# Rotation tables on GpSimd's queue, and a shorter first wait: one change to a hybrid decoder layer on eight cores

## The diff under test

1. The wait in table_load goes, and with it SP's part in the tables. GpSimd loads the first pair after its last weight product, and each later pair right behind the sum that follows the last use of the old one (NEXT in place of TABLES). What DVE waits for before a rotation (rope_in0, rope_in1) is unchanged.
2. SP issues three constants, x of tile 0, the weight chunks 6 to 9, x of tile 1, bub, x of tile 2 and then the eleven others, which count on a semaphore of their own, consts2; bub has one too, bub_in. Waits for consts2 stand now where a late constant is first used: on TensorE ahead of the first scores, on ScalarE and DVE at step "dt"; DVE waits for bub_in at the first u_out. nsink is computed at step "dt".
3. ScalarE starts without a wait for constants, with a one-column Ln (warm). DVE multiplies all of the chunks 6 to 9, the first ahead of the first norm and the other three behind it; GpSimd begins with the chunks of winq.

```diff
         def project_u(t):
             if t == 0:
-                for ch in (6, 8):
-                    e.wait_ge(*at("w_vec", ch))
-                    e.wait_ge(*at("w_pool", ch + 1))
+                e.wait_ge(*end("w_vec"))
...
     def act(e):
-        e.wait_ge(*end("consts"))
-        e.wait_ge(*end("memo"))
+        e.wait_ge(*at("memo", "epst"))
+        e.activation(sst[2][:, 1:2], epst, AF.Ln).then_inc(*up("warm", "table"))
+        e.wait_ge(*at("warm", "table"))
...
-        for ch in (6, 8):
-            weight(ch, {6: 0, 8: 2}[ch])
+        weight(6, 0)
         norm(0)
+        for s in range(1, 4):
+            weight(6 + s, s)
...
     def pool(e):
         e.wait_ge(*end("consts"))
         for ch, s in WCH:
-            if ch in (6, 8):
+            if 6 <= ch < 10:
                 continue
...
+        table_load(e, 5, 0)
         for step, n in PLAN:
             if step == "job" and n[1] == "r":
...
                 e.tensor_tensor(dst, a, b, ALU.add).then_inc(*up("rope_add", (w, h, cj)))
+                if (w, h, cj) in NEXT:
+                    table_load(e, *NEXT[w, h, cj])
...
     def sp(e):
-        for dst, src in CONSTS[0:4]:
+        for dst, src in CONSTS[0:3]:
             e.dma_start(out=dst, in_=src).then_inc(*up("consts", "all", 16))
...
+        xload(0)
         for i in range(4):
             wload(i)
-        for t in range(3):
-            xload(t)
+        xload(1)
+        e.dma_start(out=bub, in_=bub_d).then_inc(*up("bub_in", "all", 16))
+        xload(2)
         for dst, src in CONSTS[4:]:
-            e.dma_start(out=dst, in_=src).then_inc(*up("consts", "all", 16))
+            e.dma_start(out=dst, in_=src).then_inc(*up("consts2", "all", 16))
         for t in range(3, NT):
...
-            if t in TABLES:
-                table_load(e, *TABLES[t])
             xload(t)
...
-    TABLES = {12: (5, 0), 25: (6, 0), 29: (6, 1), 33: (7, 0), 37: (7, 1)}
+    NEXT = {(5, 0, 3): (6, 0), (6, 0, 4): (6, 1), (6, 1, 4): (7, 0), (7, 0, 4): (7, 1)}
     def table_load(e, w, h):
         c0, num = rope_table(w, h)
-        if w > 5:
-            before = {(6, 0): (5, 0, 3), (6, 1): (6, 0, 4), (7, 0): (6, 1, 4), (7, 1): (7, 0, 4)}[w, h]
-            e.wait_ge(*at("rope_b", before))
         e.dma_start(out=rct[:, 0:num], in_=ropec_d[:, c0:c0 + num]).then_inc(*up("rope_in0", (w, h), 16))
         e.dma_start(out=rst[:, 0:num], in_=ropes_d[:, c0:c0 + num]).then_inc(*up("rope_in1", (w, h), 16))
```

More of the change, by code:

```diff
@@ L49, in last @@
         return 1 if self.known is None else self.known.n[name]
-SEMS = """consts memo w_in0 w_in1 w_in2 w_in3 w_in4 w_in5 w_vec w_pool x_in0 x_in1 x_in2 sq ln rstd hn hn_tp hnT u_acc u_out
+SEMS = """consts consts2 bub_in warm memo w_in0 w_in1 w_in2 w_in3 w_in4 w_in5 w_vec w_pool x_in0 x_in1 x_in2 sq ln rstd hn hn_tp hnT u_acc u_out
 z_tp z_act z_vec z_edge acc rope_in0 rope_in1 rope_a rope_b rope_add v_out v_tiles
@@ L568, in scores @@
             for k in range(4):
+                if n == 0 and k == 0:
+                    e.wait_ge(*end("consts2"))
                 if n == 0:
@@ L980, in dve @@
         e.wait_ge(*end("consts"))
-        e.tensor_scalar(nsink, sinkb, -1.0, None, ALU.mult).then_inc(*up("memo", "nsink"))
         def weight(ch, s):
@@ L996, in u_out @@
             e.wait_ge(*at("u_acc", t))
+            if t == 0:
+                e.wait_ge(*end("bub_in"))
             if s >= 2 and t % 8 == 0:
@@ L1039, in maxima @@
             e.wait_ge(*at("mx", n))
-            if n > 0:
-                e.wait_ge(*at("expo", (n - 1, 7)))
+            e.wait_ge(*at("expo", (n - 1, 7)) if n > 0 else at("memo", "nsink"))
             e.scalar_tensor_tensor(negm, mx, -0.125, nsink, ALU.mult, ALU.min).then_inc(*up("neg", n))
@@ L1205, in dve @@
                     value(*n[0:3])
+            if step_ == "step" and n == "dt":
+                e.wait_ge(*end("consts2"))
+                e.tensor_scalar(nsink, sinkb, -1.0, None, ALU.mult).then_inc(*up("memo", "nsink"))
             if step_ == "params":
@@ L1479, in wload @@
                 c0 = WCH[i - 6][0]
-                e.wait_ge(*at("w_vec" if c0 in (6, 8) else "w_pool", c0))
+                e.wait_ge(*at("w_vec" if 6 <= c0 < 10 else "w_pool", c0))
             e.dma_start(out=wst[s], in_=win[ch]).then_inc(*up(f"w_in{s}", ch, 16))
+        xload(0)
         for i in range(4):
             wload(i)
-        for t in range(3):
-            xload(t)
+        xload(1)
+        e.dma_start(out=bub, in_=bub_d).then_inc(*up("bub_in", "all", 16))
+        xload(2)
         for dst, src in CONSTS[4:]:
-            e.dma_start(out=dst, in_=src).then_inc(*up("consts", "all", 16))
+            e.dma_start(out=dst, in_=src).then_inc(*up("consts2", "all", 16))
         for t in range(3, NT):
```

## What the kernel has to compute

```python
def partial_rotary(x, pos):
    half = ROT_DIM // 2                       # 8 of 64 per head
    inv_freq = ROPE_THETA ** (-jnp.arange(half, dtype=jnp.float32) * 2.0 / ROT_DIM)
    ang = pos[:, None] * inv_freq[None, :]
    cos, sin = jnp.cos(ang)[None, :, None, :], jnp.sin(ang)[None, :, None, :]
    x1, x2 = x[..., :half], x[..., half:ROT_DIM]
    return jnp.concatenate([x1 * cos - x2 * sin, x2 * cos + x1 * sin, x[..., ROT_DIM:]], axis=-1)

# x: (2, 8192, 1024); per layer:
hn = rms_norm(h, ln1_g)
q, k, v, u = split(hn @ w_in + b_in)          # 512, 128, 128, 512 columns
attn = sliding_window_gqa(partial_rotary(q, pos), partial_rotary(k, pos), v, sinks)
y = gelu(s5_ssm(u, ...))
ssm = y * sigmoid(y @ w_glu + b_glu)
h = h + concat([rms_norm(attn, g_attn), rms_norm(ssm, g_ssm)]) @ w_out
h = h + conv_ffn(rms_norm(h, ln2_g), w_up, conv_w, conv_b, w_down)
return rms_norm(h, lnf_g)
```

## Baseline

| | |
|---|---|
| median of 3 runs | 1383.2 us (1381.93 to 1462.84) |
| the profiled execution | 1379.93 us, span 1378.4 us (core 6; the cores 1365.7 to 1378.4) |
| TensorE (PE) | 1013.6 us busy, 74%; granted clock 0.878 on core 6 |
| DVE, ScalarE, GpSimd | 911.0 us (66%), 658.4 us (48%), 327.4 us (24%) |
| chain that ended last | DVE 36%, PE 35%, issue 13%, DMA 6%, ACT 6% |
| in that chain: loads of x (DMA xt<-xw) | 4% |
| x loads | 64 of 512 KB, 4.1 us from issue to landing in the median |

### Profiler output for the unedited kernel

How to read it: one execution, slowest core, us unless ns; L and a number is a source line. 1 busy time by engine, 2 the same in 40 slices (tenths; PEclk the granted TensorE clock), 3 DMA queues, 4 the chain that set the end, 5 groups by cost and what they waited for, 6 DMA issues and landing times.

```text
span 1378.4 us, 20772 instructions; the slowest of 8 cores (1365.7 to 1378.4 us)
## 1 busy us (share of the span) xinstructions
PE 1013.6 (74%) x6004; PEld 504.4 (37%) x6004; DVE 911.0 (66%) x1425; ACT 658.4 (48%) x1317; POOL 327.4 (24%) x243
## 2 busy tenths in 40 slices
PE   1696678677778742332317896999999999969997
PEld 0353334334434431121101343554444444424443
DVE  2573366587988748878835596688888888833322
ACT  2784313356767844554155354555555555521111
POOL 1411333243330010000002000455545455410000
PEclk9998898888989985555558998899999999989999
DMA  5952211321111203213452164232222332123232
GB/s 161 313 177 87 77 47 33 92 74 33 48 46 63 68 26 49 51 11 61 107 166 65 57 239 180 92 123 106 93 92 92 113 117 92 62 77 122 92 123 92
DMA packets 47119, 131.65 MB, mean 96 GB/s; under 512 B 13832, under 2 KB 18568, under 8 KB 43792
## 3 DMA queue, kind: packets, MB, share of 16 engines
q1 hardware_dynamic: 47008, 130.32, 29.6%
HBM read 107.67 MB, written 20.99 MB: 93 GB/s over the span
## 4 chain that ended last, share of the span: by engine, by line
DVE 36%; PE 35%; issue 13%; DMA 6%; ACT 6%; SPq 2%; DVEq 1%; ACTq 0%; POOL 0%; POOLq 0%
PE psum L769 11%; DVE accg L1365 10%; DVE accv L1365 10%; PE psum L531 5%; PE psum L564 5%; DMA xt<-xw 4%; PE psum L727 3%; DVE mx L1038 2%; PE psum L759 2%; ACT hnb L781 1%; ACT hnT L795 1%; DMA gs<-Zp 1%; ACT pbf L802 1%; DVE xr L1338 1%; PE psum L518 1%
## 5 line engine op out<-in xcount | busy, mean ns | idle before, releaser
L759 PE MATMUL psum<-hn2T,wub 128*128 128x412 bf16 (+1 forms) x1760 | 336.8, 338 | 13.0 <-POOL wub L1435 9.6
L759 PEld LDWEIGHTS psum<-hn2T,wub 128*128 128x128 bf16 x1760 | 160.1, 97 | 189.5 <-issue 82.7
L1365 DVE SCALAR_TENSOR_TENSOR accg<-psum,cw_s,accg 128x410 f32<-128x410 f32 (+1 forms) x220 | 141.8, 645 | 46.5 <-DVE accv L1365 18.1
L531 PE MATMUL psum<-winu,hnT 128*128 128x512 bf16 x512 | 134.9, 411 | 41.1 <-ACT hnT L795 38.2
L769 PE MATMUL psum<-wdb,actT 128*128 128x512 bf16 x704 | 153.9, 382 | 12.8 <-POOL actT L1451 12.8
L1365 DVE SCALAR_TENSOR_TENSOR accv<-psum,cw_s,accv 128x410 f32<-128x410 f32 (+1 forms) x220 | 141.8, 645 | 32.1 <-DVE accg L1365 19.5
L1451 POOL TENSOR_TENSOR actT<-accg,accv 128x410 bf16<-128x410 f32 (+1 forms) x110 | 116.3, 1057 | 169.1 <-DVE accv L1365 161.7
L960 ACT ACTIVATE accg<-accg 128x410 f32<-128x410 f32 (+1 forms) x110 | 60.0, 545 | 146.8 <-DVE accg L1365 146.8
L781 ACT ACTIVATE hnb<-xt 128x1024 bf16<-128x1024 f32 x64 | 68.0, 1063 | 81.6 <-DMA xt<-xw 81.5
L769 PEld LDWEIGHTS psum<-wdb,actT 128*128 128x128 bf16 x704 | 69.2, 98 | 97.3 <-issue 15.6
L795 ACT ACTIVATE hnT<-psum 128x1024 bf16<-128x1024 bf16 x64 | 65.3, 1020 | 73.4 <-PE psum L518 72.9
(11 more groups left out here) (221 smaller groups left out, 1628.4 us busy)
## 6 DMA issues: line engine op xcount, KB each, us to landing
xt<-xw SPq DMA_DIRECT2D x64, 512.0 KB, 4.1
wus<-wup SPq DMA_DIRECT2D x22, 1024.0 KB, 6.6
wds<-wdown SPq DMA_DIRECT2D x22, 512.0 KB, 4.5
xr<-xo SPq DMA_DIRECT2D x16, 512.0 KB, 3.9
hs<-xr SPq DMA_DIRECT2D x16, 512.0 KB, 2.6
hr<-hs SPq DMA_DIRECT2D x16, 512.0 KB, 4.1
out<-ob SPq DMA_DIRECT2D x16, 512.0 KB, 2.9
wst<-win SPq DMA_DIRECT2D x15, 512.0 KB, 8.2
```

Of the source, the lines that this page charges most:

```text
L531: ins = e.matmul(ps[u_bank(t)], h[:, dc, t % 8, :], winu[:, dc, :], start=(dc == 0), stop=(dc == 7))
L759: ins = e.matmul(ps[(2 * k + gv) % 8][:, 0:n + 2], wub[fc % 2][:, dc, gv * 128:(gv + 1) * 128], hn2T[:, dc, t0:t0 + n + 2], start=(dc == 0 ...
L1365: e.scalar_tensor_tensor(a, ps[(2 * k + gv) % 8][:, 1 - i:n + 1 - i], cw3[:, ch, 1 - i:2 - i], a, ALU.mult, ALU.add).then_inc(*up("tap", ( ...
```

## Measured

New time over old: 0.9554, so faster.

| | before | after |
|---|---|---|
| median, same chip | 1381.9 us (1381.4 to 1383.2) | 1320.6 us (1319.4 to 1321.8) |
| ratio after to before | | 0.9554, 95% interval 0.9535 to 0.9573 |
| span of the profiled execution | 1378.4 us | 1319.8 us (cores 1312.3 to 1319.8) |

The change gains 4.5%, 61.4 us of the two medians; 60.7 was the sum and 1321 the forecast.

What follows compares the result with a forecast made beforehand. Bounds: TensorE's stops for x loads held behind the sync queue's table wait, and a hole in the opening's DMA stream. 53.0 + 10 - 2.3 = 60.7 off 1379.9 gave 1319.2, stated as 1321; range 1312 to 1344.

Steps and rivals of the forecast that it cites:

- the sum: The predicted gain over the whole kernel: 53.0 for stops plus 10 for the opening minus 2.3 for the new wait, 60.7 us.
- What bounds the kernel: Before about 290 us: TensorE stops for x loads held behind the sync queue's table wait; in the opening, the DMA stream.
- Stops, 53.0 us: Last two windows: TensorE's four stops of 10.4 to 12.0 us and the slow spells behind them go, 53.0 us together.
- New wait, minus 2.3: DVE's rotations wait 2.2, 2.1, 3.9 and 2.3 us for GpSimd's tables; only the fourth reaches the end, costing 2.3.
- The cover under that wait: TensorE stops only where a third rotation job needs the first one's bank: 4.8, 4.5, 3.1 and 4.2 us of slack.
- starved loads: Rival, chance 0.12: DVE shuts GpSimd out while it issues tables; pairs need 13.2 us, TensorE stops for 17.4: 1338.
- Opening, 10: Opening: Square of tile 3 starts at about 24.3 instead of 33.74 and the DMA hole closes, 10 us gained (7.5 to 12).
- DVE as the bound: Rival, chance 0.12: all DVE's table waits reach the end and each issue locks a product; gain 38, 1344.
- A stop that stays: Rival, chance 0.04: x is late for its buffer, not for the table; one remaining stop gives 13 us back, 1334.
- an opening that doesn't move: Rival, chance 0.08: the opening's DMA stream is only shifted in itself and the 10 us are lost, 1331.
- slower: Rival, chance 0.04: GpSimd loads so slow that, from 24 us per pair after the sum, the kernel is slower than before.

Runs made afterwards that it cites:

- e3: The changed kernel with the four later table pairs back on the sync queue, two x loads later than before the change: 1318.2 us, ratio 0.9556.
- e1: The kernel before with only the new table loads from GpSimd, its opening unchanged: 1327.1 us, ratio 0.9621.
- e8: The changed kernel; before each of the last four table pairs GpSimd loads the cosine table once more and waits for it: 1334.0 us, ratio 0.9676.
- e6: The changed kernel with the late constants issued ahead of x tile 7 instead of x tile 3: 1323.5 us, ratio 0.9597.
- e7: The changed kernel with the eleven winq chunks spread over tiles 5 to 17 instead of 5 to 15: 1318.0 us, ratio 0.9560.
- e12: e8 with GpSimd holding the first two sums behind each late pair until DVE's next norm is done: 1326.2 us, ratio 0.9628.
- e9: The changed kernel with two extra cosine-table loads by GpSimd before each of the last four pairs: 1344.0 us in the profiled execution, ratio 0.9754.

## Looking back

### Why the prediction was right, and where it was wrong

- *What bounds the kernel.* Right. With the wait off the x loads' way the four stops and slow spells go, in the change and in e3.
- *Stops, 53.0 us.* Right in size: e1 measures 52.2 (49.7 to 54.9) for the tables, the new wait included. The traces agree: ScalarE's copies hnT of tiles 20 and 40 stand 186.7 us apart before and 133.5 after, 53.2 less.
- *New wait, minus 2.3.* Wrong in size for the change. The pairs land 3.2 to 6.3 us after the sum where 4.7 was taken, near enough. The slowest lands at the first place, where two x loads were issued just before (105.24) and the DMA engines are busy for 0.81 of the stretch from 107.4 to 110.0 us; that the x loads would no longer burst beside the tables did not hold there. But DVE waits 4.07, 0.31, 1.58 and 0 instead of 2.2, 2.1, 3.9 and 2.3. From the second place on DVE gets there later than the working had it, which counted from TensorE's half job alone: at 142.0 it had just finished a norm, a u copy and a Zo copy. Nothing was to be deducted.
- *The cover under that wait.* This step failed: "It stops only where a third job needs the first one's bank". It holds at the first place only (7.49 us of waiting without a stop in e8). At the other three a norm that TensorE needs stands on DVE behind the rotations and the matrices' steps, and 4.71, 6.49 and 5.40 us of waiting cost TensorE 3.43, 3.29 (0.46, 1.09 and 1.74) and 5.06 (0.83 and 4.23). The forecast survived because the pairs came soon enough, and in that it was lucky; with pairs 3.6 us later the kernel is 17 us slower (e8), where the cover as counted left under 1 us to pay. The rival of starved loads, priced by that cover, was priced too low for the same reason.
- *Opening, 10.* Right in size: 9.2 beside the tables, 11.9 alone. Square of tile 3 at 23.56, forecast 24.3, and the hole is closed; that the DMA stream bounds the rest of the opening is not shown (e6, e7).
- *Starved loads.* Did not come about: no issue took more than 0.73 us, and while the slowest pair was under way, from 107.4 to 110.0 us, DVE was busy for 0.47 us only. (Its 17.4 us also counted a cover of 4.2 at the fourth place, which the forecast had given up.) The Trainium skill, SBUF — State Buffer, "A bandwidth-pool intuition that's wrong", tells of a load of about 0.62 us that took 3.1 beside a DVE instruction in a two-port mode; no run here shows such a load.
- *DVE as the bound.* Not in the change: TensorE runs without a stop. It is close, though: e8 is that rival, with 24.1 us of table waits.
- *A stop that stays, an opening that doesn't move, slower.* All three refuted by the time and the profile above.

### What to carry to other kernels

A wait in a queue that issues transfers is paid by what stands behind it, so look first for another place in the same queue: here two x loads later did as much as another engine's queue. When a wait moves to a compute engine, count its cover on that engine too: what it must still do ahead of the next piece that others need, and how long that takes once GpSimd makes up its delayed work beside it.

### What the runs showed of the hardware

- A small DVE step that met two GpSimd sums run without a pause took 3.71 us instead of 0.18: by the rows it ended at 149.65, the second sum at 149.62, so DVE did not get in between the two. With those sums held back (e12) it took 0.18. The Trainium skill, SBUF — State Buffer, "Who interferes with whom", says that a DVE instruction in a two-port mode and GpSimd lock each other out for a whole instruction; the trace agrees, and shows it over two; in which mode p_nr ran, no row shows.
- Table loads from GpSimd's queue took 0.55 us to issue and 3.8 to land in the median, from the sync queue 0.33 and 2.7 before.
- Some stops of TensorE were followed by a lower granted clock and others not, and their length alone did not decide it. In e8 TensorE stopped for 3.43 us after a stretch without a gap, and the next stretch, from 151.4, ran at a granted clock of 0.61, a mean over the levels 1.2 and 2.4 GHz; it then came back to 1.00. Behind a stop of 1.74 us at 191.19 the clock stayed at 1.00. But in e9 it also stayed at 1.00 behind a stop of 3.61 us (159.72), with one of 2.41 us shortly before it. The rows of the stretches (windows, columns as above), first the short stop and the long one of e8:

```profile
191.10:198.00 6.90, 6.81 (x44) 3.66 (x45) 6.62 (x8) 3.59 (x6) 2.81 (x1) 1.00 0.24 80
```

```profile
151.40:155.00 3.60, 3.57 (x17) 1.93 (x18) 3.39 (x6) 1.02 (x1) 1.70 (x1) 0.61 0.49 150
155.00:160.00 5.00, 5.00 (x25) 2.29 (x24) 3.26 (x5) 1.65 (x4) 1.23 (x2) 1.00 0.37 107
```

And the stop of e9, TensorE's rows and the window behind it:

```profile
152.49 3.61 PE L562 MATMUL psum<-hnT,winq 128*128 128x512 bf16 x16 [2.41 <-DVE tA L1021]
159.72 0.61 PE L518 MATMUL psum<-ident_b,hnb 128*128 128x128 bf16 x8 [3.61 <-DVE hnb L993]
```

```profile
159.70:163.00 3.30, 3.28 (x22) 1.77 (x23) 3.09 (x6) 1.02 (x1) 1.41 (x1) 1.00 0.50 164
```
